# First pairs in eight PSUM banks, output weights 2 to 7 behind the shifted inputs, key and value products between LayerNorm 1's last turns

## What was changed

In FFN 1's first pairs, gate and up go through the quarters of the input together: pair 0 for token group 0, pairs 2 and 3 (two weight pairs) for group 1, pairs 6 and 7 for group 2, the first eight pairs using four pairs of banks. The second weight unit is issued ahead of the first input. The turn of tile 7 moves behind the second key product and the turn of tile 8 behind the fourth; VectorE's sum of the output bias into a row vector moves ahead of its copies of tile 8. Output weight units 2 and 3 are issued when the shifted inputs of channel chunks 4 and 5 have landed, units 4 to 7 when those of 6 and 7 have. The last convolution pair moves behind two more half products of the output projection.

```diff
+def pair_bank(f, i):
+    if f == 1 and i < 8:
+        return 2 * (i % 4)
+    return 4 if f == 2 and i == 0 else 2 * (i % 2)
+
+def pair_free(f, i):
+    return max([q for q in range(i) if pair_bank(f, q) == pair_bank(f, i)], default=-1) + 1
...
 def pe_gate(e, m, f, i):
...
-    if i >= 2:
-        e.wait_ge(m.sem("dve_h%d" % f), i - 1)
+    if pair_free(f, i) > 0:
+        e.wait_ge(m.sem("dve_h%d" % f), pair_free(f, i))
...
+def pe_pairs_in(e, m, g, pairs):
+    t0, n = G3[g]
+    for kq in range(4):
+        e.wait_ge(m.sem("x%d_%d" % (g, kq)), 16)
+        for i in pairs:
+            w = 2 * PAIRS[1][i][1]
+            if kq == 0 and pair_free(1, i) > 0:
+                e.wait_ge(m.sem("dve_h1"), pair_free(1, i))
+            for part, signal in ((0, "pe_gate1"), (1, "pe_up1")):
+                if kq == 0 and g == 0:
+                    w_wait(e, m, w + part)
+                for k in range(4 * kq, 4 * kq + 4):
+                    mm = e.matmul(m.ps[pair_bank(1, i) + part][:, 0:n], m.wring[:, (w + part) % NW, k, :],
+                                  m.xb[:, k, t0:t0 + n], start=(k == 0), stop=(k == KC - 1))
+                if kq == 3:
+                    mm.then_inc(m.sem(signal), 1)
+
+def pe_first(e, m):
+    pe_pairs_in(e, m, 0, (0,))
+    pe_gate(e, m, 1, 1)
+    pe_up(e, m, 1, 1)
+    pe_pairs_in(e, m, 1, (2, 3))
+    for i in (4, 5):
+        pe_gate(e, m, 1, i)
+        pe_up(e, m, 1, i)
+    pe_pairs_in(e, m, 2, (6, 7))
...
 def pe_program(e, m):
+    pe_first(e, m)
     pe_ffn(e, m, 1)
-    pe_turn(e, m, "1", 7)
...
-        if j == 1:
-            pe_turn(e, m, "1", 8)
+        if j in (1, 3):
+            pe_turn(e, m, "1", 7 + j // 2)
...
     half(3, 0, 8)
-    pe_conv(e, m, 14, it)
     e.wait_ge(m.sem("act_cv"), 28)
     half(4, 0, 8)
     half(5, 0, 8)
+    pe_conv(e, m, 14, it)
     e.wait_ge(m.sem("act_cv"), 32)
...
         act_kvq(e, m, j)
-        if j == 1:
+        if j == 3:
             act_xb(e, m, "1", 8)
...
     dve_xb(e, m, "1", 7)
+    e.wait_ge(m.sem("gb"), 48)
+    e.scalar_tensor_tensor(m.gb[:, 1, :], m.bo[:, :], 1.0 / ALPHA, m.gb[:, 1, :], ALU.mult, ALU.add).then_inc(m.sem("dve_bo"), 1)
     dve_xb(e, m, "1", 8)
...
 def pool_unit(e, m, w):
...
+    if w == W_OUT + 2:
+        e.wait_ge(m.sem("hs4_1"), 64)
+        e.wait_ge(m.sem("hs5_1"), 64)
+    if w == W_OUT + 4:
+        e.wait_ge(m.sem("hs6_1"), 64)
+        e.wait_ge(m.sem("hs7_1"), 64)
...
 def pool_program(e, m):
-    pool_unit(e, m, 0)
+    for w in (0, 1):
+        pool_unit(e, m, w)
     pool_x(e, m, 0)
-    for w in (1, 2, 3):
+    for w in (2, 3):
         pool_unit(e, m, w)
```

More of the change, by code:

```diff
@@ L235, in pe_turn @@
         mm.then_inc(m.sem("pe_tr" + ln), 1)
-def pair_bank(f, i):
-    return 4 if f == 2 and i == 0 else 2 * (i % 2)
 def pe_gate(e, m, f, i):
@@ L248, in pe_gate @@
     bank = pair_bank(f, i)
-    if i >= 2:
-        e.wait_ge(m.sem("dve_h%d" % f), i - 1)
+    if pair_free(f, i) > 0:
+        e.wait_ge(m.sem("dve_h%d" % f), pair_free(f, i))
     if g == 0:
         w_wait(e, m, wg)
[L253 to L263, removed]
+    if f == 2 and fb == 0 and c == 0:
+        pe_tiles_normal(e, m, "2", 4 * (g + 1))
+    pe_unit(e, m, wg, m.ps[bank][:, 0:n], lambda k: m.xb[:, k, t0:t0 + n], m.sem("pe_gate%d" % f))
 def pe_up(e, m, f, i):
@@ L285, in pe_ffn @@
 def pe_ffn(e, m, f):
-    i = 2 if f == 2 else 0
+    i = 2 if f == 2 else 8
     for fb in range(NFB):
@@ L968, in dve_program @@
     dve_last1(e, m)
-    e.wait_ge(m.sem("gb"), 48)
-    e.scalar_tensor_tensor(m.gb[:, 1, :], m.bo[:, :], 1.0 / ALPHA, m.gb[:, 1, :], ALU.mult, ALU.add).then_inc(m.sem("dve_bo"), 1)
     e.wait_ge(m.sem("dve_bo"), 1)
```

## The program it belongs to

```python
def swiglu_ffn(x, w_gate, w_up, w_down):
    h = jax.nn.silu(x @ w_gate) * (x @ w_up)
    return h @ w_down
...
x = layer_norm(DEEPNORM_ALPHA * x + 0.5 * swiglu_ffn(x, ffn1...), ln1_g[l], ln1_b[l])
u = x @ w_in[l] + b_in[l]
q, k, v, conv_in = jnp.split(u, split_points, axis=-1)
attn_out = sliding_window_attention_with_sinks(q, k, v, attn_sinks[l])
conv_out = conformer_conv_group(conv_in, ...)   # GLU, causal depthwise conv of 31 taps, LayerNorm, silu
mixed = jnp.concatenate([attn_out, conv_out], axis=-1) @ w_out[l] + b_out[l]
x = layer_norm(DEEPNORM_ALPHA * x + mixed, ln2_g[l], ln2_b[l])
x = layer_norm(DEEPNORM_ALPHA * x + 0.5 * swiglu_ffn(x, ffn2...), ln3_g[l], ln3_b[l])
```

## Baseline

| | |
|---|---|
| Time of three runs | 2413.36, 2415.64 and 2658.62 us, median 2415.64 us |
| Time of the profiled execution | 2412.81 us, span of its slowest core 2411.8 us |
| Span of the eight cores | 2406.8 to 2411.8 us |
| TensorE busy | 2341.4 us (97%) |
| VectorE, ScalarE busy | 734.8 us (30%), 424.5 us (18%) |
| Chain that ended last | TensorE 88%, VectorE 4%, DMA 3% |
| TensorE waited for input `xb` from HBM | 19.4 us in 6 waits, the longest 11.6 us, all of them at the start |
| TensorE waited for shifted inputs (`hall_d`) | 17.5 us in 2 waits |
| TensorE waited in a turn for ScalarE's copies of the last | 9.5 us in 10 waits, the longest 5.1 us |

### One profiled run, no edit

The page is one execution under the profiler, slowest core; times in us unless marked ns, Lnnn a source line. Parts: engine busy times, 40 slices in busy tenths (PEclk is TensorE's granted clock), DMA queues, the critical chain, the costliest instruction groups (busy, mean ns, idle before and its releaser), DMA issues.

```text
span 2411.8 us, 33413 instructions; the slowest of 8 cores (2406.8 to 2411.8 us)
## 1 busy us (share of the span) xinstructions
PE 2341.4 (97%) x13297; PEld 1213.4 (50%) x13297; DVE 734.8 (30%) x1287; ACT 424.5 (18%) x964; POOL 142.1 (6%) x267
## 2 busy tenths in 40 slices
PE   6999999999999999989999799999999999999997
PEld 3664466546654566456655344444444444444443
DVE  0112211121112111578687455712111211120128
ACT  0000000000000000073666416000000000000024
POOL 2100000000000000000000000100000000000000
PEclk9999999999999999999999899999999999999999
DMA  9983444334443444316543664754444354435423
GB/s 147 209 164 59 74 69 70 59 66 77 70 70 60 72 70 71 66 53 142 97 85 65 132 138 75 116 96 73 84 70 80 66 91 70 70 73 94 77 77 122
DMA packets 56599, 212.25 MB, mean 88 GB/s; under 512 B 5888, under 2 KB 17280, under 8 KB 48384
## 3 DMA queue, kind: packets, MB, share of 16 engines
q0 software_dynamic: 42480, 165.21, 41.6%
q1 hardware_dynamic: 13968, 44.92, 5.8%
HBM read 360.55 MB, written 14.75 MB: 156 GB/s over the span
## 4 chain that ended last, share of the span: by engine, by line
PE 88%; DVE 4%; DMA 3%; issue 2%; ACT 1%; POOL 0%; DVEq 0%; SPq 0%; ACTq 0%; POOLq 0%
PE ps L214 58%; PE ps L280 25%; PE ps L471 3%; DMA area<-hall_d 1%; DMA xb<-xin 1%; DMA wring<-wst 1%; ACT xb L561 1%; DVE xb L747 1%; DVE area L877 1%; PE ps L409 1%; DVE r L778 0%; DVE area L891 0%; PE ps L340 0%; PE ps L327 0%; DVE bst L726 0%
## 5 line engine op out<-in xcount | busy, mean ns | idle before, releaser
L214 PE MATMUL ps<-xb,wring 128*128 128x384 bf16 (+3 forms) x8240 | 1487.5, 343 | 1.4 <-DMA wring<-wst 1.1
L214 PEld LDWEIGHTS ps<-xb,wring 128*128 128x128 bf16 x8240 | 805.3, 98 | 667.0 <-issue 9.1
L280 PE MATMUL ps<-area 128*128 128x512 bf16 x2904 | 630.2, 379 | 0.0
L786 DVE TENSOR_TENSOR area<-area,ps 128x384 bf16<-128x384 f32 (+1 forms) x220 | 133.6, 607 | 1142.7 <-PE ps L214 1138.7
L280 PEld LDWEIGHTS ps<-area 128*128 128x128 bf16 x2904 | 283.9, 98 | 340.8
L572 ACT ACTIVATE area<-ps 128x384 f32<-128x384 f32 (+1 forms) x220 | 117.4, 534 | 1649.1 <-PE ps L214 1635.2
L778 DVE SCALAR_TENSOR_TENSOR r<-ps,r 128x512 f32<-128x512 f32 x272 | 186.9, 690 | 370.9 <-PE ps L280 363.0
L1065 POOL DMA_DIRECT2D wring<-wst x218 | 115.6, 532 | 1616.2 <-PE ps L214 1396.8
L471 PE MATMUL ps<-wring,area 128*128 128x512 bf16 x512 | 112.5, 379 | 2.3 <-DMA wring<-wst 1.2
L471 PEld LDWEIGHTS ps<-wring,area 128*128 128x128 bf16 x512 | 49.4, 98 | 63.6 <-issue 5.7
L593 ACT ACTIVATE area<-area 128x256 bf16<-128x256 f32 x128 | 63.3, 500 | 16.9 <-DVE area L883 16.4
(11 more groups left out here) (111 smaller groups left out, 575.3 us busy)
## 6 DMA issues: line engine op xcount, KB each, us to landing
wring<-wst POOLq DMA_DIRECT2D x218, 512.0 KB, 6.1
area<-wdn POOLq DMA_DIRECT2D x31, 1408.0 KB, 11.0
r<-xrow SPq DMA_DIRECT2D x9, 1024.0 KB, 37.5
y<-r SPq DMA_DIRECT2D x7, 1024.0 KB, 3.9
area<-vec SPq DMA_DIRECT2D x5, 1024.0 KB, 9.5
xb<-xin POOLq DMA_DIRECT2D x12, 384.0 KB, 24.4
r<-hall_d SPq DMA_DIRECT2D x16, 263.0 KB, 4.8
parked<-r SPq DMA_DIRECT2D x4, 1024.0 KB, 4.2
```

The costliest lines, as they stand in the source:

```text
L214: mm = e.matmul(out, m.wring[:, w % NW, k, :], src(k), start=(k == 0), stop=(k == KC - 1))
L280: mm = e.matmul(m.ps[bank][:, :], m.hT[:, c, i * 128:(i + 1) * 128], m.dslot[slot][:, c, :], start=(c == 0), stop=(c == FB - 1))
L786: e.tensor_tensor(m.hT[:, c, t0:t0 + n], m.sil[:, i % 2, 0:n], m.ps[pair_bank(f, i) + 1][:, 0:n], ALU.mult).then_inc(m.sem("dve_h%d" % f), 1)
```

## A guess before measuring

TensorE, busy for 97% of the span, was taken to bound the kernel. Start 4.5, LayerNorm 1 6 and convolution 12 us sum to 22.5 us off 2415.6, giving 2393 us, range 2384 to 2407.

## Timing with the edit

New time over old: 0.9917, so faster.

The changed kernel takes 2394.38 us (median; 2393.46 to 2500.34), the kernel before 2414.77 us in the same comparison. The ratio is 0.9917, with a 95% interval of 0.9902 to 0.9932: 20 us less, clear of the noise and well inside 2%.

What follows compares the result with a forecast made beforehand.

Steps and rivals of the forecast that it cites:

- the start: Group 1's last input quarter: 16 matmuls of pairs 2 and 3 behind it instead of 52; 6 us, of which 4.5 kept.
- The convolution's term: Shifted-input waits of 17.5 us: 15 us go, 3 us come back as statistics feeding is no longer hidden; net 12 us.
- LayerNorm 1's term: TensorE's gap before turn 7 and slow matmuls go, 7 us; VectorE's affine work moves some 5 us forward; 6 us counted.
- The way to a slower time: Held-back weight units 4 to 7 land among parked rows, output projection stands some 20 us, first weights late: about 2420 us.

## Review

### Why the prediction was right in its sum, and where a term was off

The prediction was 2393 us, 22.5 us less than before; 2394.4 us was measured, 20 us less. It added three terms: 4.5 us at the start, 6 us at LayerNorm 1's end, 12 us at the convolution. The first held, the last came out somewhat larger, and the middle one was much too large for the core that counts. Taken back one at a time, the parts of the change cost 5.1 us (the start), 1.0 us (LayerNorm 1's end), 12.3 us (the weights held back at the convolution) and 2.9 us (the place of the last convolution pair), 21.3 us together against the 20 us that they bring at once.

**The main cause: the shifted inputs no longer share the DMAs with six units of weights.** The change holds output weight units 2 to 7 back until the shifted inputs have landed. With only these holds taken out of the changed kernel, the time went up by 12.3 us (ratio to the kernel before 0.9968 instead of 0.9917), and the waits of 10.6 and 6.9 us ahead of the convolutions of chunks 4 and 5 came back as 11.5 and 5.9 us. The 135 KB pieces of the shifted inputs land in 21.8 us (before) and 23.0 us (holds taken out) beside the weights, and in 7.2 us with the holds. That SyncE's transfers land late among GpSimd's agrees with the Trainium skill's page "DMA: Bandwidth & Descriptors", section "Queues, rings and completion order", by which each DMA engine takes packets in turn from all queues that have work for it. The order of the packets is not shown by a trace here; what sharing the engines costs is.

**The convolution's term was mis-sized by some 2 us.** Of 17.5 us of waits the prediction took off 15 and gave 3 back, because the last convolution pair now stands right before the statistics; it named no row for these 3. From slowest core to slowest core the waits fell by 14.1 us (to 3.4 us), and what was given back is one wait of 1.8 us for VectorE. There is a piece that was not counted: TensorE's mean granted clock in the 25 us of the old waits was 0.66 of its full 2.4 GHz, as this line of the trace of before says, whose last three figures are the clock, the busy share of the DMA engines and GB/s,

```profile
1332.00:1357.00 25.00, 7.50 (x68) 2.80 (x68) 5.84 (x9) 4.83 (x7) 0.00 (x0) 0.66 0.88 164
```

and the 32 products behind each wait took 3.32 us; without a wait 64 of them take 3.64 us. One such slow block is left, 3.45 us behind the last pair's wait of 2.96 us, so that the last convolutions of chunks 4 to 7 take 9.0 us together instead of 10.3. The three pieces, 14.1 and 1.3 us off and 1.8 us back, make up the 13.5 us by which the stretch to the second statistics product shrank (47.9 to 34.5 us); on the eight cores it is 14.0 us on average. The place of the pair by itself is worth about 3 us with the weights held back: with the pair put back in front, its waits for inputs were 7.5 us and the kernel took 2396.88 us.

**The start went as forecast.** The last quarter of the second token group was said to land as late as before, with 16 products behind it instead of 52; 4.5 us was kept of 6. That quarter's transfer was issued at 14.53 us before and at 15.16 us after, and took 24.4 us both times, so it landed at 38.9 and 39.6 us. With the start put back alone the time rose by 5.1 us, and FFN 1's last down products come 5.3 us earlier on average over the cores (4.4 us from slowest core to slowest core). From 66 us to LayerNorm 1 TensorE then has a single wait of 0.3 us, so nothing eats it.

**LayerNorm 1's term failed: 6 us were counted, and on the slowest core 0.7 us came.** TensorE did save what was said: the gap of 5.07 us ahead of the turn of tile 7 and the slow products behind it went, and attention's turned values were ready 7.6 us earlier relative to the last down products. The step that failed is that VectorE's affine work (LayerNorm 1's scale and shift of the residual) would move 5 us forward. It starts only when three row vectors (LayerNorm 1's scale and shift and the output bias) have come from HBM, and these are asked for when the last down product is done; VectorE's wait for tile 8's turn, which used to stand ahead of the first use of these rows, had hidden that. VectorE's bias sum, which waits for them, in the changed kernel's trace on core 4, the slowest:

```profile
1074.26 2.29 DVE L859 SCALAR_TENSOR_TENSOR area<-area 128x2048 f32<-128x2048 f32 x1 [4.87 <-DMA area<-vec]
...
1078.49 2.34 DVE L791 SCALAR_TENSOR_TENSOR r<-r,st,area 128x2048 f32<-128x2048 f32 x1
```

and on core 7, the fastest:

```profile
1068.77 2.29 DVE L859 SCALAR_TENSOR_TENSOR area<-area 128x2048 f32<-128x2048 f32 x1 [0.21 <-DMA area<-vec]
...
1073.24 2.34 DVE L791 SCALAR_TENSOR_TENSOR r<-r,st,area 128x2048 f32<-128x2048 f32 x1
```

Before, the affine work began here on core 4 and on core 7:

```profile
1086.46 2.35 DVE L759 SCALAR_TENSOR_TENSOR r<-r,st,area 128x2048 f32<-128x2048 f32 x1 [0.19 <-DVE area L970]
1085.13 2.35 DVE L759 SCALAR_TENSOR_TENSOR r<-r,st,area 128x2048 f32<-128x2048 f32 x1 [0.18 <-DVE area L970]
```

Counted from the start of the last run of down products (1061.74 and 1054.75 us on core 4, 1060.49 and 1053.93 us on core 7), it begins 23.7 us after it instead of 24.7 on core 4, and 19.3 instead of 24.6 on core 7: 1.0 us forward on the one and 5.3 us on the other, where the forecast holds. Sixteen affine operations of 2.35 us follow, 38 us, and attention's second scores wait for VectorE behind them: 5.1 us on core 4, 0.7 us on core 7. So the stretch from the last down products to the last convolution of group 0 fell from 264.3 us (the slowest core before) to 263.6 us on core 4 and to 257.5 us on core 7; the mean over the cores fell by 3.8 us. That VectorE is the limit was shown by making three of the eight tiles' affine nearly free: the changed kernel then took 2388.82 us, 6.0 us less by the ratios, and all cores needed 256.6 to 257.0 us for that stretch. With the old order of the turns the same lighter affine gave nothing, 2396.04 against 2396.72 us. Putting only the old order back into the changed kernel cost 1.0 us, with an interval too wide to be more than a hint.

**Why the sum came so near.** In part this was luck. Averaged over the cores the span fell by 22.7 us (2409.9 to 2387.2 us), which is the forecast, but with the convolution 2.0 us and the start 0.8 us above what was said of them and LayerNorm 1 2.2 us below. The metric is the slowest core, and the cores are now 9.6 us apart (2382.8 to 2392.4 us) where they were 5 us apart; the core whose row vectors came last, core 4, gained least. From slowest core to slowest core the profiled executions differ by 19.4 us: 4.4 at the start, 0.7 at LayerNorm 1, 13.5 at the convolution and 0.8 behind it. There LayerNorm 1's shortfall of 5.3 us was covered by less than half.

**The way to a slower time did not come about.** Units 4 to 7 of the output weights, held back until the last shifted inputs had landed, were to collide with four parked rows of 1 MB. In the changed kernel's trace they are issued at 1346.9 to 1349.1 us, the parked rows from 1350.1 us on, and the output projection runs from 1372 to 1432 us without a wait; the wait of 1.2 us for weights that the kernel before had there is gone too.

### What to carry to other kernels

Where small transfers that are needed now share the DMAs with large ones that are needed later, hold the large ones back behind the landing of the small ones: it took four waits in GpSimd's program and was worth 12 of 20 us here. When a gap on the busiest engine is closed, look at what the next engine on the way waits for at that moment, a transfer included, because an old gap may have hidden it. And read the gain on every core: the mean may show the forecast while the slowest core shows less.

### What the runs showed of the hardware that was not expected

The same three row vectors, asked for at the same point of the program, were all there at about 1068.8 us on core 7 and at 1074.3 us on core 4 of one execution, though core 4 came to that point only 0.8 us later: its median landing was 9.9 us against 6.9 us. It is not a matter of the core: in the run with the lighter affine core 4's median landing was 6.5 us. In the traces of all eight kernels, of two neighbours (cores 0 and 1, 2 and 3, 4 and 5, 6 and 7) the one that asked later, by its own count from its first instruction, had the longer landing in 29 of 32 cases, by up to 3.5 us, and in the other three they asked within 0.2 us of each other; no other way of pairing the cores gives more than 27. So neighbours seem to be in each other's way; what they share was not tested. Taking VectorE's affine down gave every core the same 257 us for the stretch, though the rows' landings still ranged from 6.5 to 10.3 us, so in the changed kernel this scatter of transfers made almost all of the scatter between the cores there.
